# Five more single-use places in the first lap of a weight ring

## The chip, the cores and the metric

The kernel runs on the 8 cores of one Trainium2 chip. The cores do not talk to each other: each computes 64 of the 512 rows of the result, and every core reads the whole stream of weights. The time of a run is that of the slowest core, in device microseconds (us). PE is the tensor engine, DVE the vector engine, ACT the scalar engine, POOL is GpSimd, and SP is the engine whose queue issues every load.

## The reference, cut to what matters

Two layers on a 512 x 1024 input in float32. Layer 0 mixes by sparse attention and a state-space model, layer 1 by a gated mix over chunks; each is followed by a gated feed-forward block.

```
for layer in range(2):
    y = rms_norm(h, gains[layer, 0])
    y = attn_ssm_mixer(y, ...) if layer == 0 else chunked_gmlp(y, ...)
    h = h + rms_norm(y, gains[layer, 1])
    y = (silu(z @ w_gate) * (z @ w_up)) @ w_down      # z = rms_norm(h, gains[layer, 2])
    h = h + rms_norm(y, gains[layer, 3])
```

What matters here is the weights. They are cut into 219 units of 128 x 1024 float32 (512 KB each) that PE uses strictly in order.

## The kernel before

**The stream.** Units are numbered in the order of use: 0 to 30 make the keys, values, queries, compressed blocks, state-space inputs (`U_XBC`, `U_C`, `U_Z`), 31 to 38 the output projection of layer 0 (`U_OUT0`), 39 to 82 gate and up of its feed-forward (`U_GU0`), 83 to 104 its down projection (`U_DN0`), 105 to 120 and 121 to 136 the input of the gated mix (`U_V`, `U_U`), 137 to 152 its output (`U_OUT1`), 153 to 196 and 197 to 218 the second feed-forward (`U_GU1`, `U_DN1`). In the text, "unit 45" is that number. Units 11 to 18, 31 to 42 and 121 to 218 go to PE as they are; of each of the others ACT makes a high part (`whi`, L504) and DVE, or POOL for some, the low part in place (L941, L848), and PE multiplies both.

**The places.** A unit is loaded into a place of 4 KB per partition. `C_RING` has 32 places, the ring. After the first lap its places are filled again in turn: `load` (L429) waits until the counter `unit_used` says that the place's unit was used. From unit 102 on, unit n goes into the place of unit n - 32; the units 70 to 101 follow units 39 to 33 places back, since the first lap is longer than the ring. PE's last matmul of a unit raises that counter. The first lap, `FIRST_LAP`, has 39 places: the 32 of the ring, of which 21 lie under tiles of earlier work and come free one after another, and 7 that are used once or twice before something else takes them: four under the slots for high parts (`W_LATE`), one in the tail of the state-space data (`T_LAST` in the changed code), two under feed-forward tiles (`HID_SLOTS`). A first load into a place that other data held waits for the last reader: the lines `elif u == first_x` and so on, in `load`.

**SP's queue.** SP issues the loads one by one in a written order; a wait holds everything behind it. In the first lap the order is that of the units, but for the four units 39 to 42, which come after unit 51. After unit 65 SP waits for the gated state-space result and loads the first row of gains; units 66 and 67 wait for the last scores, units 68 and 69 for the last but one product of probabilities and values (`pv_done` at `HEADS - 1`). A row of gains also follows unit 82.

**PE's order around the change.** Attention and state-space model up to 166 us, with rows of the output projection between; the last rows of it; a boundary (norm, sum, transposition); 11 chunks of four units of the feed-forward (unit 39 to 82), of which the first takes whole float32 units and the rest high and low parts; 22 rows of the down projection; and so on to the end.

**Other tiles that the change touches.** `mix_at` holds `mixed` and, behind it, `ylo`, the low parts of the stacked input, written by DVE (L1250) after the boundary. Before that, two units of `U_Z` lie in these two places. `tail_at` holds state-space tiles, later `v_t` and `y_whole`. `hid` holds the feed-forward tiles, two of which each chunk writes.

The functions that the diff touches, and what calls them:

Of the kernel before, what the change touches and what calls it, by code (L numbers as in the profile page):

```python
# [16 lines left out]
SEQ = 512  # L17
RMS_EPS, LN_EPS = 1e-6, 1e-5
HEADS, GROUPS, HEAD_DIM = 8, 2, 64
# [7 lines left out]
P = 128  # L27
KT = D_MODEL // P
TT = SEQ // P
# [3 lines left out]
UNIT = 1024  # L33
# [11 lines left out]
U_C = U_XBC + 6  # L45
U_Z = U_C + 2
U_OUT0 = U_Z + 4
U_GU0 = U_OUT0 + KT
# [6 lines left out]
U_END = U_DN1 + FT  # L55
XT_SLOT = 7
W_SLOTS, W_LATE = 6, 4
W_KEPT = W_SLOTS - W_LATE
R_SLOTS = 11
Y_SLOTS, K_SLOTS, X_SLOTS, F_SLOTS, L_SLOTS = 8, 2, 3, 2, 2  # L60
HALF = P // 2
ALL_SLOTS = R_SLOTS + W_KEPT + Y_SLOTS + X_SLOTS + F_SLOTS + L_SLOTS + 2 * K_SLOTS
C_RING = [(U_C + i) % R_SLOTS for i in range(R_SLOTS)] + list(range(R_SLOTS, ALL_SLOTS))
HID_SLOTS, HID_TILES = 2, 8
Y_EARLY = 2 * OWN
FIRST_LAP = (C_RING[:KT] + [ALL_SLOTS + i for i in range(W_LATE)] + C_RING[KT:-K_SLOTS]
             + [ALL_SLOTS + W_LATE] + C_RING[-K_SLOTS:] + [ALL_SLOTS + W_LATE + 1 + i for i in range(HID_SLOTS)])
WHOLE_CHUNKS = 1
U_SPLIT = U_GU0 + 4 * WHOLE_CHUNKS
WARM_START, WARM = 34, 12  # L70
# [38 lines left out]
def raw_slot(u):  # L109
    if u < U_C:  # L110
        return u % R_SLOTS
    i = u - U_OUT0
    if i < 0:
        return ALL_SLOTS + W_LATE + 1 + HID_SLOTS + u - U_C
    return FIRST_LAP[i] if i < len(FIRST_LAP) else C_RING[(i - len(FIRST_LAP)) % len(C_RING)]


def raw_signal(u):

    return ALL_SLOTS + u - U_C if U_C <= u < U_OUT0 else raw_slot(u)  # L120


def raw_count(u):

    return sum(raw_signal(v) == raw_signal(u) for v in range(u + 1))


def slot_before(u):

    earlier = [v for v in range(u) if raw_slot(v) == raw_slot(u)]  # L130
    return earlier[-1] if earlier else None


def build(nc, x, x_cols, gains, stream, cols, w2, ln_w, ln_b, w_s, key_pad, out):
# [10 lines left out]
    base = [16512 // 4]  # L145

    def at(name, shape, dt=f32, where=None):

        size = int(np.prod(shape[1:])) * (2 if dt is bf16 else 4)
        if where is None:  # L150
            where = base[0]
            base[0] += -(-size // 32) * 8
            assert base[0] * 4 <= 229344, (name, base[0] * 4)
        return nc.alloc_sbuf_tensor_at(name, list(shape), dt, offset=where * 4)
# [18 lines left out]
    mix_at = base[0]  # L173
# [3 lines left out]
    unit_at = [base[0] + i * UNIT for i in range(R_SLOTS)]  # L177
# [9 lines left out]
    f_at = base[0]  # L187
# [8 lines left out]
    tail_at = base[0]  # L196
# [11 lines left out]
    blk = at("blk", [P, 2, 16, 2 * N_CMP], where=x_at)  # L208
    dec, Mt = at("dec", [P, HEADS, P], where=hn_at), at("Mt", [P, HEADS, P], where=hn_at + HEADS * P)
    pad0 = at("pad0", [P, SEQ], where=base[0] + 2 * SEQ)  # L210
    prob, probT = at("prob", [P, 3, SEQ]), at("probT", [P, 2, SEQ])
    vN = at("vN", [P, TT, 256])
    rstd_row = at("rstd_row", [P, SEQ])
    late_end = base[0]
# [25 lines left out]
    hid_at = base[0]  # L240
# [13 lines left out]
    vstat, vmv = at("vstat", [P, 4, 6]), at("vmv", [P, 8])  # L254
    assert base[0] <= k_at
    unit_at += [w_at + i * UNIT for i in range(W_KEPT, W_SLOTS)] + [tail_at + UNIT] + [hid_at + 2 * (FT - HID_TILES) * P + i * UNIT for i in range(HID_SLOTS)]
    unit_at += [tail_at + UNIT, tail_at, f_at, f_at + UNIT, mix_at, mix_at + UNIT]
    assert 2 * HID_TILES * P == HID_SLOTS * UNIT and unit_at[ALL_SLOTS + W_LATE + 1] >= late_end
    raw_tiles = [at(f"raw{i}", [P, UNIT], where=where) for i, where in enumerate(unit_at)]
    low_tiles = [at(f"low{i}", [P, UNIT], f32r, where=where) for i, where in enumerate(unit_at)]  # L260

# [1 line left out]
    with ctx:  # L263
        ps = ctx.enter_context(nc.psum_tensor("ps", [P, 8, 512], f32))

        def sem(name):
            return ctx.enter_context(nc.semaphore(name))


        raw_loaded = [sem(f"raw_loaded{i}") for i in range(ALL_SLOTS + W_LATE + 1 + HID_SLOTS)]  # L270
# [122 lines left out]

        @block.sync
        def _(sp):
            first_y = U_OUT0 + R_SLOTS + W_LATE
            first_x = U_OUT0 + R_SLOTS + W_SLOTS + Y_SLOTS
            first_f = first_x + X_SLOTS + K_SLOTS
            first_l = first_f + F_SLOTS
            second_keys = first_l + L_SLOTS + 1  # L400

            def load(u):
                s = raw_slot(u)
                before = slot_before(u)
                if before is not None:
                    sp.wait_ge(unit_used, before + 1)
                elif u == U_C:
                    sp.wait_ge(sq_summed, 1)
                elif u == first_y:
                    sp.wait_ge(unit_used, U_C)  # L410
                elif u == first_y + 2 * (TT // 2):
                    sp.wait_ge(unit_used, U_Z)
                elif u == U_GU0:
                    sp.wait_ge(unit_used, U_OUT0)
                elif u == first_x:
                    sp.wait_ge(ssm_mm, SSM_CB)
                elif u == first_x + X_SLOTS:
                    sp.wait_ge(qk_done, HEADS)
                elif u == first_f:
                    sp.wait_ge(ssm_mm, SSM_STATE)  # L420
                    sp.wait_ge(xdt_done, 2)
                elif u == first_l:
                    sp.wait_ge(ssm_mm, SSM_DIAG)
                elif u == second_keys:
                    sp.wait_ge(qk_done, 2 * HEADS)
                elif u == second_keys + K_SLOTS:
                    sp.wait_ge(biased, 2 * HEADS)
                    sp.wait_ge(pv_done, HEADS - 1)
                sp.dma_start(raw_tiles[s][:], stream[u]).then_inc(raw_loaded[raw_signal(u)], 16)  # L429

            def gain(layer, k):

                row = gains[layer, k:k + 1, :]
                if layer:
                    sp.dma_start(rows_gained[0:1, :], row).then_inc(gain_loaded, 16)
                else:
                    sp.dma_start(rows_gained[:], row.broadcast_to([P, D_MODEL])).then_inc(gain_loaded, 16)

            sp.dma_start(cols_t[:], cols[:, :]).then_inc(cols_loaded, 16)
            load(U_KC)  # L440
            for i in range(KT // 2):
                sp.dma_start(xT[:, 2 * i:2 * i + 2, :].rearrange("p k n -> p (k n)"),
                             x_cols[i]).then_inc(xt_loaded[i], 16)
                if i == 0:
                    load(U_KC + 1)
            for u in range(U_VV, U_KS):
                load(u)
            for u in range(U_KS, XT_SLOT):
                load(u)
            sp.dma_start(pad0[:], key_pad[0:1, :].broadcast_to([P, SEQ])).then_inc(pad_loaded, 16)  # L450
            sp.wait_ge(whole_lo_done, KT)
            sp.wait_ge(sq_done, KT)
            for u in range(XT_SLOT, R_SLOTS):
                load(u)
            sp.dma_start(w2s[:].rearrange("p y k d -> p (y k) d"),
                         w2[0].rearrange("y (k p) d -> p (y k) d", p=P)).then_inc(w2_loaded, 16)
            first_turn = U_OUT0 + len(FIRST_LAP)
            for u in (*range(R_SLOTS, U_GU0), *range(U_SPLIT, first_y + Y_EARLY), *range(U_GU0, U_SPLIT),
                      *range(first_y + Y_EARLY, first_turn)):
                if u == U_C:  # L460
                    sp.dma_start(h[:], x[:, :]).then_inc(x_loaded, 16)
                load(u)
                if u == second_keys - 1:
                    sp.wait_ge(y_gated, 1)
                    gain(0, 1)
            ends = (U_DN0, U_OUT1, U_DN1)
            u = first_turn
            for m in range(3):
                while u < ends[m]:
                    load(u)  # L470
                    u += 1
                    if u == U_U + 4:
                        sp.wait_ge(t_tr, FC)
                        for q in range(4):
                            sp.dma_start(lnw[32 * q:32 * q + 1, :], ln_w[0:1, 512 * q:512 * q + 512]).then_inc(lnw_loaded, 16)
                sp.wait_ge(h_done, m + 1)
                if m == 1:

                    sp.dma_start(ws[:].rearrange("p g t -> p (g t)"), w_s[:, :]).then_inc(ws_loaded, 16)
                    sp.wait_ge(hsq_done, 2)  # L480
                    sp.dma_start(lnb_row[:], ln_b[0:1, :]).then_inc(lnb_loaded, 16)
                layer, post = divmod(m + 1, 2)
                gain(layer, 1 if post == 0 else 3)
            while u < U_END:
                load(u)
                u += 1
            for hf in range(2):
                sp.wait_ge(final_done, 1)
                sp.dma_start(out[:, 512 * hf:512 * hf + 512], h[HALF * hf:HALF * hf + HALF, 0:512]).then_inc(out_written, 16)
            sp.wait_ge(out_written, 32)  # L490
# [1574 lines left out]
```

## Time and profile before

| | |
|---|---|
| three runs, us | 427.83, 428.38, 443.06; median 428.38 |
| the profiled execution | 429.08 us |
| its spans, cores 0 to 7 | 422.6, 424.4, 424.2, 423.5, 425.4, 426.1, 422.3, 426.3 us |
| granted clock, cores 0 to 7 | 0.987 to 0.998 |
| core 7: PE, DVE, ACT, POOL busy | 398.2, 241.6, 196.1, 49.9 us |
| moved by DMA | 120.20 MB, mean 282 GB/s |

The profile is of core 7, the slowest. The profiled execution took 429.08 us, its span from the first to the last instruction is 426.3 us; 2.8 us lie around it. Times in the rows are counted from the start of the span.

### The profile page before, as it was taken

The page shows a single profiled execution, that of the slowest core. Times are in us where ns is not written, and L with a number is a line of the kernel's source. Part 1 is how long each engine was busy: PE and PEld are TensorE (multiplying, and loading weights), DVE is VectorE, ACT ScalarE, POOL GpSimd, SP SyncE. Part 2 cuts the span into 40 slices and gives each one's busy share as a digit, 9 for nine tenths or more (in the row PEclk, how much of TensorE's full clock was granted, in tenths as well). Part 3 has the DMA queues.
Part 4 walks back from the last instruction along what each step waited for, and adds up shares of the span by engine and source line. Part 5 has one row for each costly group of instructions (what it writes and reads, how often), then busy time and mean ns, then how long its engine had stood idle before and what let it go on. Part 6 is the DMA issues. An engine that isn't in the chain of part 4 may idle for free.

```text
span 426.3 us, 5538 instructions; the slowest of 8 cores (422.3 to 426.3 us)
## 1 busy us (share of the span) xinstructions
PE 398.2 (93%) x2056; PEld 265.3 (62%) x2056; DVE 241.6 (57%) x394; ACT 196.1 (46%) x326; POOL 49.9 (12%) x56
## 2 busy tenths in 40 slices
PE   6999999999899899999999999999999999998763
PEld 5799857788778665588888788777533343331110
DVE  1774997979956830699999998797310030000001
ACT  3662458412376542778777877875302030101000
POOL 0005029624213100100000000120000010000000
PEclk9699999999999999999999999999999999999998
DMA  7949589972969979579999999999999999999991
GB/s 196 319 144 291 169 253 302 338 261 61 334 187 294 326 231 281 213 231 309 294 319 335 336 326 321 319 338 331 309 332 316 351 323 325 319 339 332 327 310 35
DMA packets 33705, 120.20 MB, mean 282 GB/s; under 512 B 4231, under 2 KB 4359, under 8 KB 33677
## 3 DMA queue, kind: packets, MB, share of 16 engines
q1 hardware_dynamic: 33678, 119.85, 87.4%
q8 instruction: 16, 0.26, 0.3%
q14 instruction: 11, 0.09, 0.2%
HBM read 119.57 MB, written 0.26 MB: 281 GB/s over the span
## 4 chain that ended last, share of the span: by engine, by line
PE 62%; issue 19%; DVE 13%; ACT 3%; DMA 2%; SPq 0%; POOLq 0%; POOL 0%; DVEq 0%; ACTq 0%
PE ps L1569 8%; PE ps L1562 7%; PE ps L1571 7%; PE ps L1570 7%; PE ps L1575 5%; DVE low L941 3%; DMA xT<-in_x_cols 2%; PE ps L1418 2%; PE ps L1408 2%; PE ps L1410 2%; PE ps L1409 2%; PE ps L1489 2%; PE ps L1419 2%; PE ps L1420 2%; DVE conv_acc L1088 2%
## 5 line engine op out<-in xcount | busy, mean ns | idle before, releaser
L941 DVE TENSOR_TENSOR low<-raw,whi 128x1024 fp32r<-128x1024 f32 x89 | 105.6, 1231 | 17.5 <-ACT whi L504 16.5
L504 ACT ACTIVATE whi<-raw 128x1024 fp32r<-128x1024 f32 x101 | 101.9, 1055 | 14.6 <-DMA raw<-in_stream 9.1
L1562 PE MATMUL ps<-raw,y_own 128*64 128x512 f32 x240 | 53.9, 596 | 0.9 <-DVE y_own L1287 0.9
L1569 PE MATMUL ps<-whi,yhi 128*128 128x512 f32 x112 | 45.6, 407 | 1.9 <-DVE low L941 1.5
L1571 PE MATMUL ps<-whi,ylo 128*128 128x512 f32 x112 | 43.8, 391 | 0.0
L1570 PE MATMUL ps<-low,yhi 128*128 128x512 f32 x112 | 43.8, 391 | 0.0
L839 POOL TENSOR_TENSOR rst<-stat,half 128x1 f32<-128x1 f32 x9 | 5.9, 657 | 260.5 <-DVE stat L1234 117.7
L1562 PEld LDWEIGHTS ps<-raw,y_own 128*64 128x64 f32 x240 | 16.5, 137 | 31.1 <-issue 30.7
L848 POOL TENSOR_TENSOR low<-raw,whi 128x1024 fp32r<-128x1024 f32 x12 | 28.5, 2398 | 41.0 <-ACT whi L504 41.0
L1562 PE MATMUL ps<-raw,hid_own 128*64 128x512 f32 x88 | 23.7, 611 | 9.0 <-DMA raw<-in_stream 8.9
L1408 PE MATMUL ps<-whole_hi,whi 128*128 128x512 f32 (+1 forms) x80 | 30.0, 374 | 0.5 <-DVE conv_acc L1088 0.5
L1410 PE MATMUL ps<-whole_hi,low 128*128 128x512 f32 (+1 forms) x80 | 29.5, 368 | 0.0
L1409 PE MATMUL ps<-whole_lo,whi 128*128 128x512 f32 (+1 forms) x80 | 29.4, 368 | 0.0
L1273 DVE TENSOR_TENSOR rows_gained<-ps,rows_gained 128x512 f32<-128x512 f32 x2 | 1.4, 691 | 49.3 <-ACT junk L512 49.3
L1569 PEld LDWEIGHTS ps<-whi,yhi 128*128 128x128 f32 x112 | 21.0, 188 | 9.4 <-DVE low L941 3.6
L1571 PEld LDWEIGHTS ps<-whi,ylo 128*128 128x128 f32 x112 | 21.0, 188 | 4.6
L1570 PEld LDWEIGHTS ps<-low,yhi 128*128 128x128 f32 x112 | 21.0, 188 | 3.8
L1562 PEld LDWEIGHTS ps<-raw,hid_own 128*64 128x64 f32 x88 | 5.0, 134 | 27.7 <-issue 26.9
L512 ACT ACTIVATE junk<-ps 128x512 bf16<-128x512 f32 x6 | 3.6, 598 | 39.9 <-PE ps L1562 36.3
L1338 DVE SCALAR_TENSOR_TENSOR prod<-ps,rst,act_out 128x256 f32<-128x256 f32 x5 | 2.4, 484 | 33.4 <-ACT act_out L786 33.4
L1418 PE MATMUL ps<-whi,whole_hi 128*128 128x288 f32 (+1 forms) x48 | 16.1, 335 | 2.5 <-DVE conv_acc L1088 1.5
L1569 PE MATMUL ps<-whi,hid 128*128 128x512 f32 x44 | 17.3, 394 | 0.1
(295 smaller groups left out, 684.9 us busy)
## 6 DMA issues: line engine op xcount, KB each, us to landing
raw<-in_stream SPq DMA_DIRECT2D x219, 512.0 KB, 11.7
xT<-in_x_cols SPq DMA_DIRECT2D x4, 512.0 KB, 10.9
rows_gained<-in_gains SPq DMA_DIRECT2D x2, 512.0 KB
h<-in_x SPq DMA_DIRECT2D x1, 512.0 KB, 10.3
ws<-in_w_s SPq DMA_DIRECT2D x1, 512.0 KB, 10.9
pad<-in_key_pad SPq DMA_DIRECT2D x1, 256.0 KB, 16.0
out_h<-h SPq DMA_DIRECT2D x2, 128.0 KB, 2.3
cols_t<-in_cols SPq DMA_DIRECT2D x1, 134.0 KB, 2.3
```

What stands on the lines that cost most here:

```text
L504: nc.scalar.activation(whi[:, hi_slot(k), :], raw_tiles[raw_slot(k)][:], ACT.Copy).then_inc(hi_done, 1)
L848: nc.gpsimd.tensor_tensor(low_tiles[raw_slot(k)][:], raw_tiles[raw_slot(k)][:], whi[:, hi_slot(k), :].bitcast(f32), ALU.subtract).then_inc ...
L941: V_.tensor_tensor(low_tiles[raw_slot(k)][:], raw_tiles[raw_slot(k)][:], whi[:, s, :].bitcast(f32), ALU.subtract).then_inc(lo_done, 1)
L1408: T.matmul(out_ps, w_hi, y_hi, start=(kt == 0), stop=False)
L1409: T.matmul(out_ps, w_hi, y_lo, start=False, stop=False)
L1410: last = T.matmul(out_ps, w_lo, y_hi, start=False, stop=(kt == KT - 1))
L1418: T.matmul(out_ps, whole_hi[:, t, kt, :], w_hi, start=(kt == 0), stop=False)
L1562: last = T.matmul(ps[HALF * hf:HALF * hf + HALF, bank, :], operands[hf], raw_tiles[raw_slot(k)][:, 512 * hf:512 * hf + 512], start=first, ...
L1569: T.matmul(o, y[0], w_hi, start=first, stop=False)
L1570: T.matmul(o, y[0], w_lo, start=False, stop=False)
L1571: return T.matmul(o, y[1], w_hi, start=False, stop=last_k)
L1575: return T.matmul(o, y, raw_tiles[raw_slot(k)][:, c], start=first, stop=last_k)
```

## The change

Nothing that is computed changes, and no byte of the stream. The last unit of `U_Z` (unit 30) moves from behind `mixed` to the place of `probT`. Five places are added to the first lap, each used once: `Y_LOW` (under `ylo`) for unit 37, `T_FIRST` (under the state-space tail) for unit 38, and three `HID_MID` places under feed-forward tiles for units 45, 52 and 58. So the first lap has 44 places, the ring turns from unit 75 on, and from unit 105 on unit n goes into the place of unit n - 32. The order in which SP fills the first lap is now `BY_RELEASE`, that in which places come free: `Y_LOW` as the 7th, `T_FIRST` behind `T_LAST`, and `HID_LAST` and `HID_MID` at the end, the latter behind a wait for the last product of probabilities and values (`pv_done` at `HEADS`). The other units move up: ring places that held units 37, 38, 45, 52, 58 hold the next ones. The five places have no semaphores of their own; they raise those of the four `W_LATE` places, and in the first lap SP waits, ahead of a load, until the load before it on the same semaphore has landed.

```diff
--- before.py
+++ after.py
@@ -63,8 +63,21 @@
 C_RING = [(U_C + i) % R_SLOTS for i in range(R_SLOTS)] + list(range(R_SLOTS, ALL_SLOTS))
 HID_SLOTS, HID_TILES = 2, 8
 Y_EARLY = 2 * OWN
-FIRST_LAP = (C_RING[:KT] + [ALL_SLOTS + i for i in range(W_LATE)] + C_RING[KT:-K_SLOTS]
-             + [ALL_SLOTS + W_LATE] + C_RING[-K_SLOTS:] + [ALL_SLOTS + W_LATE + 1 + i for i in range(HID_SLOTS)])
+W_PLACES = [ALL_SLOTS + i for i in range(W_LATE)]
+T_LAST = ALL_SLOTS + W_LATE
+HID_LAST = [T_LAST + 1 + i for i in range(HID_SLOTS)]
+T_FIRST = HID_LAST[-1] + 1 + U_OUT0 - U_C
+HID_MID = [T_FIRST + 1 + i for i in range(3)]
+Y_LOW = HID_MID[-1] + 1
+FIXED = {6: Y_LOW, 7: T_FIRST, **dict(zip(range(KT, KT + W_LATE), W_PLACES)), **dict(zip((14, 21, 27), HID_MID))}
+TURNING = C_RING[:-K_SLOTS] + HID_LAST + [T_LAST] + C_RING[-K_SLOTS:]
+FIRST_LAP = []
+while len(FIRST_LAP) < len(FIXED) + len(TURNING):
+    FIRST_LAP.append(FIXED[len(FIRST_LAP)] if len(FIRST_LAP) in FIXED else TURNING[sum(s in TURNING for s in FIRST_LAP)])
+BY_RELEASE = (C_RING[:6] + [Y_LOW] + C_RING[6:R_SLOTS + Y_EARLY] + W_PLACES + C_RING[R_SLOTS + Y_EARLY:-K_SLOTS]
+              + [T_LAST, T_FIRST] + C_RING[-K_SLOTS:] + HID_LAST + HID_MID)
+FIRST_LOADS = [U_OUT0 + FIRST_LAP.index(s) for s in BY_RELEASE]
+U_TURN = U_OUT0 + len(FIRST_LAP)
 WHOLE_CHUNKS = 1
 U_SPLIT = U_GU0 + 4 * WHOLE_CHUNKS
 WARM_START, WARM = 34, 12
@@ -111,18 +124,24 @@
         return u % R_SLOTS
     i = u - U_OUT0
     if i < 0:
-        return ALL_SLOTS + W_LATE + 1 + HID_SLOTS + u - U_C
+        return HID_LAST[-1] + 1 + u - U_C
     return FIRST_LAP[i] if i < len(FIRST_LAP) else C_RING[(i - len(FIRST_LAP)) % len(C_RING)]
 
 
 def raw_signal(u):
 
-    return ALL_SLOTS + u - U_C if U_C <= u < U_OUT0 else raw_slot(u)
+    if U_C <= u < U_OUT0:
+        return ALL_SLOTS + u - U_C
+    s = raw_slot(u)
+    return s if s < T_FIRST else W_PLACES[(s - T_FIRST) % W_LATE]
 
 
 def raw_count(u):
 
-    return sum(raw_signal(v) == raw_signal(u) for v in range(u + 1))
+    def turn(v):
+        return U_OUT0 + FIRST_LOADS.index(v) if U_OUT0 <= v < U_TURN else v
+
+    return sum(raw_signal(v) == raw_signal(u) and turn(v) <= turn(u) for v in range(U_END))
 
 
 def slot_before(u):
@@ -208,7 +227,9 @@
     blk = at("blk", [P, 2, 16, 2 * N_CMP], where=x_at)
     dec, Mt = at("dec", [P, HEADS, P], where=hn_at), at("Mt", [P, HEADS, P], where=hn_at + HEADS * P)
     pad0 = at("pad0", [P, SEQ], where=base[0] + 2 * SEQ)
-    prob, probT = at("prob", [P, 3, SEQ]), at("probT", [P, 2, SEQ])
+    prob = at("prob", [P, 3, SEQ])
+    probt_at = base[0]
+    probT = at("probT", [P, 2, SEQ])
     vN = at("vN", [P, TT, 256])
     rstd_row = at("rstd_row", [P, SEQ])
     late_end = base[0]
@@ -254,8 +275,10 @@
     vstat, vmv = at("vstat", [P, 4, 6]), at("vmv", [P, 8])
     assert base[0] <= k_at
     unit_at += [w_at + i * UNIT for i in range(W_KEPT, W_SLOTS)] + [tail_at + UNIT] + [hid_at + 2 * (FT - HID_TILES) * P + i * UNIT for i in range(HID_SLOTS)]
-    unit_at += [tail_at + UNIT, tail_at, f_at, f_at + UNIT, mix_at, mix_at + UNIT]
-    assert 2 * HID_TILES * P == HID_SLOTS * UNIT and unit_at[ALL_SLOTS + W_LATE + 1] >= late_end
+    unit_at += [tail_at + UNIT, tail_at, f_at, f_at + UNIT, mix_at, probt_at]
+    unit_at += [tail_at] + [hid_at + 2 * P * j for j in (2, 6, 10)] + [mix_at + UNIT]
+    assert len(unit_at) == Y_LOW + 1
+    assert 2 * HID_TILES * P == HID_SLOTS * UNIT and unit_at[HID_LAST[0]] >= late_end
     raw_tiles = [at(f"raw{i}", [P, UNIT], where=where) for i, where in enumerate(unit_at)]
     low_tiles = [at(f"low{i}", [P, UNIT], f32r, where=where) for i, where in enumerate(unit_at)]
 
@@ -393,11 +416,9 @@
 
         @block.sync
         def _(sp):
-            first_y = U_OUT0 + R_SLOTS + W_LATE
-            first_x = U_OUT0 + R_SLOTS + W_SLOTS + Y_SLOTS
+            first_x = R_SLOTS + W_KEPT + Y_SLOTS
             first_f = first_x + X_SLOTS + K_SLOTS
             first_l = first_f + F_SLOTS
-            second_keys = first_l + L_SLOTS + 1
 
             def load(u):
                 s = raw_slot(u)
@@ -406,26 +427,30 @@
                     sp.wait_ge(unit_used, before + 1)
                 elif u == U_C:
                     sp.wait_ge(sq_summed, 1)
-                elif u == first_y:
+                elif s == R_SLOTS:
                     sp.wait_ge(unit_used, U_C)
-                elif u == first_y + 2 * (TT // 2):
+                elif s == R_SLOTS + 2 * (TT // 2):
                     sp.wait_ge(unit_used, U_Z)
-                elif u == U_GU0:
+                elif s == W_PLACES[0]:
                     sp.wait_ge(unit_used, U_OUT0)
-                elif u == first_x:
+                elif s == first_x:
                     sp.wait_ge(ssm_mm, SSM_CB)
-                elif u == first_x + X_SLOTS:
+                elif s == first_x + X_SLOTS:
                     sp.wait_ge(qk_done, HEADS)
-                elif u == first_f:
+                elif s == first_f:
                     sp.wait_ge(ssm_mm, SSM_STATE)
                     sp.wait_ge(xdt_done, 2)
-                elif u == first_l:
+                elif s == first_l:
                     sp.wait_ge(ssm_mm, SSM_DIAG)
-                elif u == second_keys:
+                elif s == ALL_SLOTS - K_SLOTS:
                     sp.wait_ge(qk_done, 2 * HEADS)
-                elif u == second_keys + K_SLOTS:
+                elif s == HID_LAST[0]:
                     sp.wait_ge(biased, 2 * HEADS)
                     sp.wait_ge(pv_done, HEADS - 1)
+                elif s == HID_MID[0]:
+                    sp.wait_ge(pv_done, HEADS)
+                if U_OUT0 <= u < U_TURN and raw_count(u) > 1:
+                    sp.wait_ge(raw_loaded[raw_signal(u)], 16 * (raw_count(u) - 1))
                 sp.dma_start(raw_tiles[s][:], stream[u]).then_inc(raw_loaded[raw_signal(u)], 16)
 
             def gain(layer, k):
@@ -454,17 +479,15 @@
                 load(u)
             sp.dma_start(w2s[:].rearrange("p y k d -> p (y k) d"),
                          w2[0].rearrange("y (k p) d -> p (y k) d", p=P)).then_inc(w2_loaded, 16)
-            first_turn = U_OUT0 + len(FIRST_LAP)
-            for u in (*range(R_SLOTS, U_GU0), *range(U_SPLIT, first_y + Y_EARLY), *range(U_GU0, U_SPLIT),
-                      *range(first_y + Y_EARLY, first_turn)):
+            for u in (*range(R_SLOTS, U_OUT0), *FIRST_LOADS):
                 if u == U_C:
                     sp.dma_start(h[:], x[:, :]).then_inc(x_loaded, 16)
                 load(u)
-                if u == second_keys - 1:
+                if raw_slot(u) == T_FIRST:
                     sp.wait_ge(y_gated, 1)
                     gain(0, 1)
             ends = (U_DN0, U_OUT1, U_DN1)
-            u = first_turn
+            u = U_TURN
             for m in range(3):
                 while u < ends[m]:
                     load(u)
```

## Rows read from the trace of the kernel before

**Rows 1.** The page, its slices of the span (40 equal ones, 10.7 us each).

```profile
DMA  7949589972969979579999999999999999999991
GB/s 196 319 144 291 169 253 302 338 261 61 334 187 294 326 231 281 213 231 309 294 319 335 336 326 321 319 338 331 309 332 316 351 323 325 319 339 332 327 310 35
```

**Rows 2.** Stretches: start:end, length, busy of PE, PEld, DVE, ACT, POOL; clock; DMA.

```profile
93.00:108.00 15.00, 14.44 (x79) 12.07 (x77) 14.44 (x25) 3.77 (x7) 4.80 (x2) 1.00 0.29 92
156.00:162.00 6.00, 6.00 (x36) 3.37 (x35) 0.00 (x0) 1.17 (x2) 0.00 (x0) 1.00 0.47 177
...
178.00:186.00 8.00, 8.00 (x33) 5.52 (x32) 8.00 (x8) 6.42 (x8) 0.00 (x0) 1.00 0.37 83
...
200.00:220.00 20.00, 20.00 (x92) 16.21 (x91) 18.68 (x21) 16.03 (x22) 0.00 (x0) 1.00 1.00 299
220.00:300.00 80.00, 77.79 (x357) 62.31 (x356) 69.63 (x77) 59.39 (x76) 4.54 (x4) 1.00 1.00 330
...
386.00:416.00 30.00, 21.47 (x82) 4.56 (x82) 0.48 (x1) 1.67 (x4) 0.00 (x0) 1.00 0.97 319
```

**Rows 3.** Waits of PE from 380 to 426 us: total, times, longest (us).

```profile
PE ps L1562 <- DMA raw<-in_stream: 8.9, 19, 1.0
```

**Rows 4.** Loads issued 276 to 401 us: ns of issue, first and last; issue to landing.

```profile
L429 SPq DMA_DIRECT2D raw<-in_stream x82: 327/399/4937, 276.8 to 400.3; - x82
...
DMA to landing us min/median/max: 8.6/17.8/22.3
```

**Rows 5.** Timeline of the end, PE's and SP's rows: start, us, what.

```profile
418.91 1.08 PE L1562 MATMUL ps<-raw,hid_own 128*64 128x512 f32 x4 [0.15 <-DMA raw<-in_stream]
...
423.02 1.16 SPq L489 DMA_DIRECT2D out_h<-h  x2
```

**Rows 6.** SP's own waits, whole span: total, times, longest (us).

```profile
SPq L429 <- PE ps L1571: 93.3, 72, 11.9
...
SPq L428 <- PE ps L1539: 6.7, 1, 6.7
```

**Rows 7.** Loads issued 225 to 275 us, as rows 4.

```profile
L429 SPq DMA_DIRECT2D raw<-in_stream x32: 327/328/583, 225.5 to 269.3; - x32
...
DMA to landing us min/median/max: 8.7/11.1/14.8
```

**Rows 8.** Loads issued 90 to 101 us (units 43, 44), as rows 4.

```profile
L429 SPq DMA_DIRECT2D raw<-in_stream x2: 327/327/327, 90.8 to 98.1; - x2
...
DMA to landing us min/median/max: 3.2/3.3/3.4
```

**Rows 9.** DMA issues near 141.2 us, unit 65 the later: count, size, median to landing.

```profile
raw<-in_stream SPq DMA_DIRECT2D x2, 512.0 KB, 14.1
```

**Rows 10.** The timeline from 155 to 192 us, rows of PE, DVE and ACT.

```profile
164.98 1.09 PE L1533 MATMUL ps<-probT,vN 128*64 128x128 f32 x16
166.00 3.70 PE L1575 MATMUL ps<-raw,mixed 128*128 128x512 f32 x8
...
168.82 0.69 DVE L1236 TENSOR_TENSOR rows_gained<-ps,rows_gained 128x512 f32<-128x512 f32 x1 [14.38 <-ACT junk L512]
...
177.66 2.95 ACT L504 ACTIVATE whi<-raw 128x1024 fp32r<-128x1024 f32 x3
```

**Rows 11.** SP's timeline, 158 to 171 us: the nine loads from unit 69.

```profile
158.00 12.06 SPq L429 DMA_DIRECT2D raw<-in_stream  x9
```

**Rows 12.** DMA issue of 158.0 us (unit 69), as rows 9.

```profile
raw<-in_stream SPq DMA_DIRECT2D x1, 512.0 KB, 6.5
```

**Rows 13.** Loads issued 182 to 187 us (units 78 to 81), as rows 4.

```profile
L429 SPq DMA_DIRECT2D raw<-in_stream x4: 328/328/328, 182.0 to 186.4; - x4
...
DMA to landing us min/median/max: 3.7/5.3/5.5
```

**Rows 14.** The issue of 169.7 us (unit 77), as rows 9.

```profile
raw<-in_stream SPq DMA_DIRECT2D x1, 512.0 KB, 8.7
```

**Rows 15.** Loads issued 189 to 225 us (units 83 to 104), as rows 4.

```profile
L429 SPq DMA_DIRECT2D raw<-in_stream x22: 327/328/371, 189.1 to 223.8; - x22
...
DMA to landing us min/median/max: 8.0/10.4/12.7
```

## The prediction

> **What bounds the kernel now.** Read the slices first [rows 1]: in the second half of the span the DMA engines are at 9 tenths in every slice and move 302 to 351 GB/s; in the first half there are holes. By stretches [rows 2], the DMA share is 0.29 from 93 to 108 us, 0.47 from 156 to 162 and 0.37 from 178 to 186, then 1.00 from 200 on. PE is busy there too, so which of the two sets the end is read from the last stretch: from 386 to 416 us PE is busy 21.5 of 30.0 us, and it waits for loads 19 times, 8.9 us in all [rows 2, 3]. The last load is issued at 400.3 us [rows 4], and PE's last weight matmuls, 418.9 us, wait for it; out goes the result at 423.0 [rows 5]. So the stream ends the kernel. A unit of 524 KB at the 330 GB/s of 220 to 300 us is 1.59 us.
>
> Then SP's waits [rows 6]: 93.3 us in 72 waits for PE to leave a place. Loads are late because places are full, but that costs nothing while the DMA engines have others in hand. From 225 us on every load lands 8.7 us or more after its issue, 8.6 or more from 276 on [rows 4, 7], against 3.2 to 3.4 for one that finds the queue empty [rows 8]. So from about 200 us on there is always a backlog of several units; the holes lie ahead of that. The end can only move by what is moved in those holes.
>
> **The change part by part.** *Nothing on the engines.* No instruction of PE, DVE, ACT or POOL is added. The move of unit 30 costs nothing: probabilities are transposed on PE behind that unit's matmuls, so the first write into `probT` was behind them already; if not, ACT would wait there.
>
> *Unit 37 in `Y_LOW`* has no reader to wait for and goes out one place earlier. The places behind it carry the next units at their old times. It is one unit, 1.6 us, in the hole from 93 to 108 us [rows 2].
>
> *Unit 38 in `T_FIRST`* goes out right behind unit 65, at 141.2 + 0.4 us. Unit 65 is the later of two whose median is 14.1 us to landing [rows 9], so it lands near 156 and unit 38 near 158, in time for its rows, whose stretch begins at 166.0 [rows 10]: 8 us of cover. Behind it the row of gains moves by 1.6 us; DVE wants it at 168.8 [rows 10].
>
> *Units 45, 52, 58 in `HID_MID`.* This is an added wait, for the last product of values: 164.98 + 1.09 = 166.1 us [rows 10]. Behind it on SP stand these three and the refills of six places that before went out among nine loads from 158.0 to 170.1 us [rows 11]. The DMA queue runs dry: unit 69, issued at 158.0, landed at 164.5 [rows 12]; what takes its turn lands at about 164.7, with the unit 38 ahead partly in the hole of 156 to 162. A first unit issued at 166.1 lands at 169.3 to 171.5, by 3.2 to 5.4 us (empty queue or some in it [rows 8, 13]). The other eight at 1.59 us end at 182 to 184. Before, the batch ended at 169.7 + 8.7 = 178.4 [rows 14], and then came the hole to 182.0, when the chunk's first unit leaves a place [rows 13]. So the new wait only moves a hole. ACT wants unit 45 as the third copy from 177.66, near 179.6 [rows 10]: 8 us of cover.
>
> *The lead at 182 us.* Before, units 0 to 77 are issued by then: 78. After, 0 to 80: 81. That is three, not five, because the places of units 37 and 38 now hold 43 and 44 and come free at 182 us and later, not at 169. Three units are 3 x 1.59 = 4.8 us. Up to unit 104 each load is released at the old time or sooner, and the old latencies there are 8.0 us and more [rows 15], of which the lead leaves 3.2, so most of it is kept.
>
> *The lead at unit 105.* From there on unit n follows unit n - 32 in both kernels. Its place is left by unit 73, at 225.5 us in both, since PE, not the stream, sets that pace. The load took 8.7 us before [rows 7]; after, it can't land sooner than a load with little ahead of it. The bounds are 3.2 us (empty queue [rows 8]), which would allow 5.5 and so the whole lead of 4.8, and some 8 us (the backlog is what keeps the engines fed), which would allow nearly nothing. The nearest row is that of 182 to 187 us: the same chunks, the same release every 1.4 us, one or two units ahead, median 5.3 [rows 13]. I take 5.3: 8.7 - 5.3 = **3.4 us** are left of the lead.
>
> The Trainium skill (DMA: Bandwidth & Descriptors, Anatomy of one DMA) gives about 2.0 us fixed plus bytes over 436 GB/s, on another issuing path; for 524 KB that is an estimate of 3.2 us. The lone loads [rows 8] agree, those with one ahead [rows 13] take 2 us more; by the rule alone the gain would be the full 4.8, 423.6 us, which lies inside the forecast's own range.
>
> *From 105 to the end.* The smallest later latency is 8.6 us [rows 4]; 3.4 less is 5.2, still at the 5.3, so 0.1 at most is lost. At the end PE's 8.9 us of waits for loads [rows 3] have room for 3.4. SP's extra waits in the first lap are for loads 12 to 22 places earlier in its queue, and the 14.1 us of [rows 9] are some 9 units, so these have landed; an issue takes SP 0.33 us [rows 7] against 1.59 of DMA, so it is not the bound even if each wait cost as much again.
>
> **The sum.** Against its own time: 429.1 - 3.4 = 425.7 us. That execution is 0.7 above the median of the runs, so the forecast is 428.4 - 3.4 = **425.0 us**, within 422.8 (4.8, and 0.8 of spread) and 427 (1.4).
>
> **The rivals.**
>
> *The backlog was needed.* For: from 200 to 220 us the engines show a share of 1.00 at only 299 GB/s [rows 2], 1.75 us a unit, with fewer units queued than at the end. If loads keep to that with a short queue, each of the first twelve from unit 105 gives back 0.16 us, 1.9 in all, or the whole lead is gone: 426.9 to 428.4. Against: four loads in a row with one or two ahead came at 5.3.
>
> *All five count.* Five units at 1.59 us are 8.0: 420.4. It needs unit 105 on PE earlier, or a landing 0.7 us after the issue. Nothing in the rows frees PE earlier; what speaks for it is only that 8.0 is less than the 8.9 of [rows 3].
>
> *The added wait bites.* If unit 45 lands after 179.6 us, the second chunk and all uses behind it move by the excess, and so do the releases. Were its latency as long as the worst of the last stage, 22.3 us [rows 4], it would land at 188.4, 8.8 late; unit 105 would be issued at 234.3 and land at 239.6, against 225.5 + 8.7 = 234.2, so the end is 5.4 later: 433.8. It decides from 13.5 us of latency on (179.6 - 166.1), and costs more than it brings from 3.4 us beyond that. Against: at 166 us the queue is empty.
>
> *It does not do what it says* is half of the forecast: of five places, the ring takes back two at 182 us and 1.4 us more at unit 105.
>
> **How the numbers follow.** Forecast 0.66; backlog 0.20; all five 0.08; the wait 0.06. The range reaches from below the full lead (422.0) to no change (428.4), leaving out the wait and most of all five. A measurement of this kernel tells about 2% from no change, 8.6 us. None of the forecast's or the backlog's cases reaches that, all five is just short of it, with spread 0.04; the wait passes it from 12 us beyond the cover, 0.02. So within 2%: 0.94.
>
> **What would show it.** In the changed kernel: the hole of 178 to 186 us smaller and a new one of 165 to 168; load 81 issued at about 182.0; unit 105 issued at 225.5 as before but landing after about 5.3 us, not 8.7; the smallest latency past 276 us near 5.2; the last load some 3.4 us sooner, with PE's waits for loads at the end down to about 5.5 us. Wrong would be: unit 105 issued at another time, ACT waiting for unit 45 at 179 us, or PE waiting for unit 38 at 166.

## The result

| | before | after |
|---|---|---|
| median of 6 runs each, us | 428.11 | 425.38 |
| profiled execution, us | 429.1 | 425.57 |
| its span, slowest core, us | 426.3 | 423.5 |

The ratio is 0.9935 (95% interval 0.9913 to 0.9958): 2.8 us sooner, between 1.8 and 3.7. One of the six runs of each kernel was in a slow state (443.06 and 443.15 us), and the ratio leaves it out. The forecast was 425.0 us in a range of 422.0 to 428.4 (422.8 to 427 beside the sum).

The windows of after, core 7 (columns as in [rows 2]: stretch, its length, PE, PEld, DVE, ACT and POOL busy, granted clock, DMA share, GB/s):

```profile
93.00:108.00 15.00, 14.43 (x82) 12.20 (x81) 14.37 (x25) 4.49 (x8) 4.79 (x2) 1.00 0.37 116
156.00:162.00 6.00, 6.00 (x28) 2.98 (x24) 0.00 (x0) 1.17 (x2) 0.00 (x0) 1.00 0.81 277
162.00:166.00 4.00, 4.00 (x24) 2.10 (x23) 0.00 (x0) 0.27 (x1) 0.00 (x0) 1.00 0.11 45
166.00:170.00 4.00, 4.00 (x18) 2.34 (x17) 0.97 (x3) 1.67 (x5) 0.04 (x1) 1.00 0.65 175
178.00:186.00 8.00, 8.00 (x34) 5.87 (x33) 7.80 (x9) 6.02 (x8) 0.00 (x0) 1.00 0.88 289
186.00:190.00 4.00, 4.00 (x20) 3.24 (x19) 3.38 (x4) 4.00 (x6) 0.00 (x0) 1.00 0.99 201
...
220.00:300.00 80.00, 77.81 (x360) 62.41 (x360) 69.62 (x77) 59.35 (x76) 5.46 (x4) 1.00 0.99 319
386.00:416.00 30.00, 22.21 (x88) 4.94 (x84) 0.33 (x1) 1.03 (x3) 0.00 (x0) 1.00 0.90 301
```

Beside [rows 2], the share of 178 to 186 us has gone from 0.37 to 0.88, that of 156 to 162 from 0.47 to 0.81 and that of 93 to 108 from 0.29 to 0.37; a new hole lies at 162 to 166, share 0.11, where SP stands at the added wait.

The loads of after at the points that the prediction named, in order of time (issue of the first and the last, us; issue to landing below each, the lines between left out): unit 45 behind the added wait, unit 81, unit 105, units 106 to 109, and all from 276 us on.

```profile
L454 SPq DMA_DIRECT2D raw<-in_stream x1: 328/328/328, 165.4 to 165.4; - x1
DMA to landing us min/median/max: 5.4/5.4/5.4
...
L454 SPq DMA_DIRECT2D raw<-in_stream x1: 327/327/327, 181.3 to 181.3; - x1
DMA to landing us min/median/max: 4.6/4.6/4.6
...
L454 SPq DMA_DIRECT2D raw<-in_stream x1: 328/328/328, 224.9 to 224.9; - x1
DMA to landing us min/median/max: 4.9/4.9/4.9
...
L454 SPq DMA_DIRECT2D raw<-in_stream x4: 327/328/328, 226.3 to 230.7; - x4
DMA to landing us min/median/max: 7.4/7.6/7.7
...
L454 SPq DMA_DIRECT2D raw<-in_stream x82: 327/328/3356, 276.2 to 397.4; - x82
DMA to landing us min/median/max: 7.3/16.2/20.4
```

The waits of PE for loads at the end, and of SP where the added wait stands (who waits, for whom, us, times, mean):

```profile
PE ps L1585 <- DMA raw<-in_stream: 7.6, 14, 1.1
...
SPq L454 <- PE ps L1594: 92.8, 69, 9.8
SPq L454 <- PE ps L1556: 7.6, 1, 7.6
```

The timeline of after at two places that the added loads could have stopped, and at its end (start, length, operation, idle time before in brackets):

```profile
165.26 3.70 PE L1598 MATMUL ps<-raw,mixed 128*128 128x512 f32 x8
...
176.92 2.94 ACT L527 ACTIVATE whi<-raw 128x1024 fp32r<-128x1024 f32 x3
...
416.09 1.08 PE L1585 MATMUL ps<-raw,hid_own 128*64 128x512 f32 x4 [0.16 <-DMA raw<-in_stream]
```

PE takes unit 38's rows at 165.26, and ACT makes three copies in a row from 176.92 on, of which unit 45 is the third, at 178.8. Neither has idle time before it: the added wait of 7.6 us on SP stops no engine. The last weight matmuls begin at 416.1 us, 2.8 sooner than in [rows 5].

**Where the time came from.** The unit that lands next, followed through both traces (mean of the eight cores in the profiled executions; "sooner" is before less after):

| unit | lands before, us | lands after, us | sooner |
|---|---|---|---|
| 81 | 190.7 | 184.6 | 6.1 |
| 104 | 230.8 | 226.0 | 4.8 |
| 105 | 232.5 | 228.0 | 4.5 |
| 106 | 234.0 | 231.1 | 2.9 |
| 110 | 240.3 | 238.0 | 2.2 |
| 152 | 310.4 | 308.0 | 2.3 |
| 218 (last) | 416.8 | 414.0 | 2.8 |

In every core 81 units are issued when the ring reopens (at 178.7 to 181.3 us), against 78. The 4.8 us of three units hold up to unit 104. Unit 105 is issued at the same time in both kernels (223.7 and 223.6 us), and within the next few units the lead is cut to some 2 to 3 us: from unit 105 to 106 it falls in every core, by 0.7 to 2.7. The means stand for one execution of each kernel, in which single cores differ widely: at unit 110 the lead is between -0.9 and 5.8 us.

### The profile page after: what moved, and what is told of

Read it like the earlier page. It is cut to its first block, busy times and chain, and to the rows that moved or that the text cites. A ratio compares the mean times of both kernels' runs of the same rounds, so it can differ in the third digit from the quotient of the medians.

```text
span 423.5 us, 5551 instructions; the slowest of 8 cores (419.6 to 423.5 us)
## 1 busy us (share of the span) xinstructions
PE 395.6 (93%) x2056; PEld 264.0 (62%) x2056; DVE 243.8 (58%) x394; ACT 195.9 (46%) x326; POOL 50.8 (12%) x56
## 4 chain that ended last, share of the span: by engine, by line
PE 62%; issue 18%; DVE 13%; ACT 3%; DMA 2%; SPq 0%; POOLq 0%; POOL 0%; DVEq 0%; ACTq 0%
PE ps L1592 8%; PE ps L1585 8%; PE ps L1594 7%; PE ps L1593 7%; PE ps L1598 5%; DVE low L964 3%; DMA xT<-in_x_cols 2%; PE ps L1441 2%; PE ps L1431 2%; PE ps L1433 2%; PE ps L1432 2%; PE ps L1512 2%; PE ps L1442 2%; PE ps L1443 2%; DVE conv_acc L1111 2%
```

## The experiments

The theory: the stream ends the kernel; the gain is the number of units issued ahead when the ring reopens, three, cut where a place is refilled at PE's pace. The rivals: the holes filled in the first lap count in bytes (so each of the five places counts), or the added wait costs something that the gain hides. Each kernel is compared with the kernel before on the same chip: the median of its runs, and the ratio with its 95% interval in brackets. The experiments form three groups on three chips, where the kernel before takes 427.8 (the five places and the added wait), 423.8 (where the lead is lost) and 423.9 us (both caps). The diffs are against the changed kernel.

**Which of the five places count.** The changed kernel again, then two parts of it alone.

> The changed kernel itself, on the chip of the next three, so that they can be set against it. Every theory: 2.5 to 3 us under the kernel before, a ratio of 0.993 to 0.995; unit 105 lands some 5 us after its issue at about 225 us.

Measured: 426.54 us, ratio 0.9961 (0.9935 to 0.9987). That is 1.7 us by the ratio, less than expected, though the interval reaches into the expected ratios.

*Only `Y_LOW` and `T_FIRST`:*

```diff
-FIXED = {6: Y_LOW, 7: T_FIRST, **dict(zip(range(KT, KT + W_LATE), W_PLACES)), **dict(zip((14, 21, 27), HID_MID))}
+FIXED = {6: Y_LOW, 7: T_FIRST, **dict(zip(range(KT, KT + W_LATE), W_PLACES))}
...
-              + [T_LAST, T_FIRST] + C_RING[-K_SLOTS:] + HID_LAST + HID_MID)
+              + [T_LAST, T_FIRST] + C_RING[-K_SLOTS:] + HID_LAST)
```

> Only Y_LOW and T_FIRST are kept; the three HID_MID places and their wait are gone. Theory of the lead at 182 us: the places of units 37 and 38 now hold 43 and 44 and come free 13 us later, so 78 units are issued by 182 us as in the kernel before: no lead, the time of the kernel before, ratio 0.999 to 1.001, and the hole ahead of 182 us is longer. Rival, every place counts for itself: two units of 1.59 us sooner, 3.2 us under the kernel before, ratio 0.9925.

Measured: 427.63 us, ratio 0.9989 (0.9961 to 1.0016): no gain that could be told, and 3.2 us, the rival's, lies outside. The windows of its slowest core:

```profile
162.00:166.00 4.00, 4.00 (x19) 1.81 (x19) 0.00 (x0) 0.00 (x0) 0.00 (x0) 1.00 1.01 321
178.00:186.00 8.00, 8.00 (x32) 5.35 (x31) 7.78 (x8) 6.85 (x9) 0.06 (x1) 1.00 0.24 71
```

Two units more are fetched early, but they only leave a deeper hole at 178 to 186 us, 0.24 against the 0.37 of [rows 2] (0.41 against 0.53 as means of the cores): 78 units are issued when the ring reopens, as before. A hole filled ahead of a full ring is a hole dug later.

*Only the three `HID_MID`:*

```diff
-FIXED = {6: Y_LOW, 7: T_FIRST, **dict(zip(range(KT, KT + W_LATE), W_PLACES)), **dict(zip((14, 21, 27), HID_MID))}
+FIXED = {**dict(zip(range(KT, KT + W_LATE), W_PLACES)), **dict(zip((14, 21, 27), HID_MID))}
...
-BY_RELEASE = (C_RING[:6] + [Y_LOW] + C_RING[6:R_SLOTS + Y_EARLY] + W_PLACES + C_RING[R_SLOTS + Y_EARLY:-K_SLOTS]
-              + [T_LAST, T_FIRST] + C_RING[-K_SLOTS:] + HID_LAST + HID_MID)
+BY_RELEASE = (C_RING[:R_SLOTS + Y_EARLY] + W_PLACES + C_RING[R_SLOTS + Y_EARLY:-K_SLOTS]
+              + [T_LAST] + C_RING[-K_SLOTS:] + HID_LAST + HID_MID)
...
-                if raw_slot(u) == T_FIRST:
+                if raw_slot(u) == T_LAST:
```

(The last two lines keep the wait for the gated result and the row of gains where they were.)

> Only the three HID_MID places with their wait are kept; Y_LOW and T_FIRST are gone. Theory of the lead at 182 us: 81 units are issued by then as with all five, so the time is that of the changed kernel, ratio to the kernel before 0.993 to 0.995. Rival, every place counts for itself: three fifths of its gain, 1.6 us, ratio 0.996.

Measured: 426.58 us, ratio 0.9957 (0.9927 to 0.9988): by the medians what all five bring, within 0.1 us. 81 units are issued when the ring reopens. Its slowest core:

```profile
162.00:166.00 4.00, 4.00 (x24) 1.91 (x22) 0.00 (x0) 0.27 (x1) 0.00 (x0) 1.00 0.00 0
178.00:186.00 8.00, 8.00 (x33) 5.74 (x32) 8.00 (x9) 6.04 (x9) 0.00 (x0) 1.00 0.98 315
```

The times alone would not tell this from three fifths of the gain: the ratio that the rival gave, 0.996, is as near. The landings tell it. The last unit lands at 414.5 us with all five places, at 414.5 with the three and at 417.1 with the two (one execution each on this chip, means of the cores). If each place counted for a fifth, the three would land it 1.7 us behind the five (two thirds of the 2.6 us between the two and the five).

**The added wait.** The first five refills of the ring go out ahead of the three loads that wait for the last product of values:

```diff
-            for u in (*range(R_SLOTS, U_OUT0), *FIRST_LOADS):
+            for u in (*range(R_SLOTS, U_OUT0), *FIRST_LOADS[:-3], *range(U_TURN, U_TURN + 5), *FIRST_LOADS[-3:]):
...
-            u = U_TURN
+            u = U_TURN + 5
```

> The changed kernel, but the first five refills of the ring (units 75 to 79, whose places are free by 165 us) go ahead of the three loads that wait for the last product of values. Theory: the wait only moves a hole. The DMA engines work from 162 to 166 us, and are idle as long ahead of 182 us instead, with 81 units issued by then as before: the time of the changed kernel within 0.7 us. Rival, the added wait costs lead: the hole of 162 to 169 us comes back as 2 to 4 us less.

Measured: 426.12 us, ratio 0.9953 (0.9928 to 0.9979), 0.4 us from the changed kernel, as expected, and well inside both intervals. Its slowest core:

```profile
162.00:166.00 4.00, 4.00 (x24) 2.21 (x24) 0.00 (x0) 0.95 (x3) 0.00 (x0) 1.00 1.00 329
178.00:186.00 8.00, 8.00 (x38) 6.56 (x37) 7.22 (x9) 6.09 (x9) 0.00 (x0) 1.00 0.63 145
```

The hole of 162 to 166 us is gone and one at 178 to 186 is back. The wait moves a hole; it costs nothing that these runs can tell.

**Where the lead is lost.** From unit 105 on each unit goes into a place that PE leaves at its own pace. If that is the cap, a stream made 5.6 us shorter ahead of it brings nothing, and the same cut behind it counts. Units 96 to 99, or 160 to 163, load 128 of 1,024 columns:

```diff
-                sp.dma_start(raw_tiles[s][:], stream[u]).then_inc(raw_loaded[raw_signal(u)], 16)
+                w = 128 if u in range(96, 100) else UNIT
+                sp.dma_start(raw_tiles[s][:, 0:w], stream[u][:, 0:w]).then_inc(raw_loaded[raw_signal(u)], 16)
...
-                nc.scalar.activation(whi[:, hi_slot(k), :], raw_tiles[raw_slot(k)][:], ACT.Copy).then_inc(hi_done, 1)
+                w = 128 if k in range(96, 100) else UNIT
+                nc.scalar.activation(whi[:, hi_slot(k), 0:w], raw_tiles[raw_slot(k)][:, 0:w], ACT.Copy).then_inc(hi_done, 1)
```

(DVE's low parts likewise; for 160 to 163 the load alone, with `range(160, 164)`. These kernels leave out the rest of the four units: PE multiplies what lay in the place before, so its work is the same and the result is not.)

> The changed kernel with units 96 to 99 cut to an eighth: 128 of 1024 columns are loaded and split, PE multiplies what lay there before. That takes 4 x 7/8 x 1.59 = 5.6 us of transfers out of the stretch ahead of unit 105. Theory, the ring caps the lead at unit 105 (released by PE's use of unit 73, whatever the stream does): 105 is still issued near 225 us and lands 3.2 to 5 us later, and those behind it 5 us after their issue instead of 7.5, so 0.5 to 2.5 us under the changed kernel. Rival, only the bytes count: 5.6 us under it.

> The changed kernel with units 160 to 163 (second feed-forward, used as they are) cut to an eighth, PE multiplying what lay there before: the same 5.6 us of transfers, taken out behind the last tight place of the ring (units 153 to 156). Theory of the cap: nothing caps the lead any more, and PE's waits for loads at the end, 7.6 us in the changed kernel, have room for it: 5 to 5.6 us under the changed kernel. If units 96 to 99 bring as much, there is no cap; if this brings little, the end is PE's and not the stream's.

Measured: ahead of the cap 424.18 us, ratio 1.0003 (0.9988 to 1.0019): no gain over the kernel before. Behind it 419.36 us, 0.9907 (0.9879 to 0.9935): 3.9 us under the kernel before. The changed kernel alone did not run on this chip, so both figures hold its own gain too. Set against each other, the two kernels are 4.8 us apart by the medians, and their last units land some 4 us apart (411.6 and 407.7, means of the cores). Both bring less than expected (0.5 to 2.5 and 5 to 5.6 us under the changed kernel), but the cut counts behind the cap and not ahead of it, as the theory has it. With the cut ahead, unit 99 lands at 212.4 us (mean of the cores), 4.7 sooner than in its twin, unit 104 at 222.9 instead of 224.8, and units 105 and 110 at 227.0 and 237.2, where the twin has 227.2 and 237.2. The whole cut is gone in six units, more than half of it by unit 104: units 100 to 104 too are issued as PE leaves places, unit 104 at 217.6 us where the twin has 217.5. With the cut behind, the waits of PE for loads past 380 us are all but gone (second row; the first is of the cut ahead), which agrees with part of the 5.6 us bringing nothing more:

```profile
PE ps L1588 <- DMA raw<-in_stream: 4.7, 12, 1.0
...
PE ps L1586 <- DMA raw<-in_stream: 1.5, 5, 0.8
```

*The cap at 105 eased.* Units 81 and 106 take places of single use that are free by then, so that the places of the ring serve later units, by one unit from 82 on and by two from 107 on:

```diff
+SECOND = {81: T_FIRST, 106: T_LAST}
...
-    return FIRST_LAP[i] if i < len(FIRST_LAP) else C_RING[(i - len(FIRST_LAP)) % len(C_RING)]
+    if i < len(FIRST_LAP):
+        return FIRST_LAP[i]
+    if u in SECOND:
+        return SECOND[u]
+    return C_RING[(i - len(FIRST_LAP) - sum(v < u for v in SECOND)) % len(C_RING)]
...
-                    sp.wait_ge(unit_used, before + 1)
+                    sp.wait_ge(unit_used, U_SPLIT + 1 if u in SECOND and s == T_FIRST else before + 1)
```

> The changed kernel in full, with two of its single-use places used a second time: T_FIRST for unit 81 (free when unit 43 was used) and T_LAST for unit 106 (free when unit 72 was used). Refills from 107 on are released up to two uses, 2.7 us, sooner. Theory of the cap at units 105 to 110: the lead of 3.8 us at unit 104 is no longer cut to some 2.3, so 0.5 to 1.5 us under the changed kernel. Rival, the lead is lost elsewhere (the engines' rate with a short queue): the time of the changed kernel.

> The second uses together with units 96 to 99 cut to an eighth, as in the kernel with those cut alone. Theory of the cap: refills from 107 on come two uses sooner, so of the 5.6 us some 2.7 more come through than without the second uses: 2 to 3 us under that kernel. Rival, only the bytes count: no difference between the two, both 5.6 us under the changed kernel.

Measured: 423.05 us, ratio 0.9987 (0.9967 to 1.0006), and with units 96 to 99 short as well 423.65, 0.9994 (0.9973 to 1.0015). Neither can be told from the kernel before (the changed kernel itself did not run on this chip), and the two kernels with short units are 0.5 us apart where 2 to 3 were expected. Against the kernel with units 160 to 163 short, which up to there is the changed kernel, unit 105 is issued at 217.4 us instead of 223.3 (means of the cores), and unit 110 lands at 234.2 instead of 237.2, unit 136 at 275.8 instead of 278.8: the first cap is eased by 3.0 us. Unit 152 lands at 304.5 instead of 305.8 and unit 153 at 307.0 instead of 307.7: of the 3.0 us 0.7 are left. There is a second cap. The loads of the eased kernel's slowest core, 224 to 235 us and 300 to 312 us:

```profile
L459 SPq DMA_DIRECT2D raw<-in_stream x7: 327/328/328, 225.2 to 233.7; - x7
DMA to landing us min/median/max: 7.0/7.9/9.1
...
L459 SPq DMA_DIRECT2D raw<-in_stream x7: 327/328/472, 304.0 to 311.3; - x7
DMA to landing us min/median/max: 4.7/6.0/9.1
```

At 300 to 312 us (units 153 and on) half of the loads land within 4.7 to 6.0 us of their issue: there the lead has met the pace at which PE leaves places once more. What the first cap took before is now taken between 136 and 153.

**Both caps.** On a third chip: the kernel before once more (one execution, 422.42 us), the changed kernel, one with six long-free places for units 153 to 158, and one with both (five runs).

```diff
+SECOND = {81: T_FIRST, 106: T_LAST, **dict(zip(range(153, 159), W_PLACES + [Y_LOW, HID_LAST[-1] + 1 + U_Z + 2 - U_C]))}
+FREED = {81: U_GU0 + 5, **dict.fromkeys(range(153, 159), U_U)}
+OWN_SIGNAL = dict(zip((157, 158), HID_LAST))
...
-                    sp.wait_ge(unit_used, before + 1)
+                    sp.wait_ge(unit_used, FREED[u] if u in SECOND and u in FREED else before + 1)
```

(`raw_slot` as above; `raw_signal` gives units 157 and 158 those of `OWN_SIGNAL`. The late places alone leave 81 and 106 out of `SECOND`.)

> The kernel before, looked at once on the chip of the next three. Theory of the cap: the changed kernel's gain is what the latencies of this kernel at units 105 to 110 and at 153 to 156 have above some 5 us, whichever is less. On the first chip these were 8.7 and 8.6 us. On a chip that streams faster they are smaller here, and so is the gain.

> The changed kernel on the chip of the next two. Every theory: 1 to 3 us under the kernel before, a ratio of 0.993 to 0.998.

> The changed kernel with only the six late places for units 153 to 158. Theory of two caps: the lead is cut to about the same at units 105 to 110 as in the changed kernel, so the second place eased alone brings 0 to 1.2 us. If it brings as much as both together, only the second cap counts.

> The changed kernel in full with both tight places of the ring eased: T_FIRST and T_LAST hold units 81 and 106 a second time, and six places that are free once the gated mix's input is done (four under high parts, the stacked input's high and low parts; unit 120 used) hold units 153 to 158. Theory of two caps: with both eased the lead gets through to the end, 1.5 to 3.5 us under the changed kernel. Rival, the stream's own rate takes it back: within 0.7 us of the changed kernel.

Measured:

| kernel | median, us | ratio to before | interval |
|---|---|---|---|
| changed kernel | 423.50 | 0.9986 | 0.9967 to 1.0006 |
| six late places | 421.94 | 0.9956 | 0.9935 to 0.9976 |
| both | 419.67 | 0.9916 | 0.9891 to 0.9940 |

The loads of 300 to 312 us in the slowest core of the changed kernel, of the one with late places, and of the one with both:

```profile
L454 SPq DMA_DIRECT2D raw<-in_stream x8: 328/328/796, 303.3 to 311.5; - x8
DMA to landing us min/median/max: 5.2/6.2/9.4
```

```profile
L463 SPq DMA_DIRECT2D raw<-in_stream x9: 328/328/612, 299.8 to 310.3; - x9
DMA to landing us min/median/max: 15.2/16.3/18.1
```

```profile
L463 SPq DMA_DIRECT2D raw<-in_stream x8: 328/328/328, 301.5 to 309.6; - x8
DMA to landing us min/median/max: 14.1/15.0/16.7
```

With places to spare at 153 the queue does not run short there: in the same window 14 us and more lie between issue and landing instead of 5 to 9, and unit 153 itself lands 10.1 us after its issue with the late places alone and 9.1 with both, instead of 4.6 (means of the cores). The late places alone bring 1.6 us against the changed kernel by the medians, more than the 0 to 1.2 expected, but the two intervals overlap; with the first cap eased too it is 3.8 us (1.5 to 3.5 expected), and those intervals stand apart. The easing of the first cap, which by itself could not be told from no gain, brings 2.3 us by the medians once the second is eased, with intervals that overlap a little. The kernel with both leaves out nothing and is faster than the kernel before and the changed one.

On this chip the change itself brings 0.6 us or nothing, where 1 to 3 were expected. The kernel before streams faster here: from the landing of unit 152 to the last it takes 103.9 us, against 106.4 in the profiled execution of [rows 1] (means of the cores, one execution each). The smallest latency past unit 105 is 7.0 against 8.8 us (mean of the cores' smallest). Here it is that of unit 153 or 156 in every core, there that of a unit from 106 to 110 in all cores but one. So less of a lead fits through the second cap: the changed kernel is 3.4 us ahead of the kernel before at unit 152 and 1.6 at the last unit, where on the chip of the result it was 2.3 and 2.8 (profiled executions). That a faster stream makes the gain smaller agrees with the table, but no run changed the speed of the stream by itself.

## Why the prediction was right, point by point

- **What bounds the kernel: held.** A cut of the stream behind the caps puts the end 3.9 us under the kernel before, and 4.8 under the kernel with the same cut ahead of them, with the engines' work as it was.
- **Three units, not five: held.** 81 against 78 are issued when the ring reopens; the two places that add nothing to that count bring no time that could be told, and the three that do land the last unit where all five do. The rival in which all five count (420.4 us) falls with that.
- **4.8 us of lead to unit 104: held**, 4.8 as the mean of the cores, 3.8 in core 7.
- **The added wait costs nothing: held.** Unit 45 was issued at 165.4 us (166.1 expected), took 5.4 us to land (3.2 to 5.4 expected) and was there 8 us before ACT wanted it. With the refills ahead of the wait the time can't be told from that of the changed kernel. The new hole lies at 162 to 166 us, where the prediction had 165 to 168.
- **The cap at unit 105: right in its place, wrong in its size.** Unit 105 was issued at 224.9 us in core 7 (225.5 expected) and landed 4.9 later (5.3 expected). But the term "8.7 - 5.3 = 3.4 left" took 5.3 as what every load in a row can do, from four loads of one core [rows 13]. In the same kernel units 80 to 82 take 5.6, 6.2 and 6.6 us as means of the cores. The four behind unit 105 took 7.4 to 7.7 us in core 7 and 6.2 to 6.5 as means of the cores, against 9.0 to 9.5 before. So the smallest latency past 276 us is 7.3 in core 7, not 5.2, and of the lead 2.2 to 3.2 us are left at units 106 to 110, not 3.4. PE's waits at the end are 7.6 us, not 5.5; as means of the cores they fall from 8.9 to 7.3, 1.6 where the last unit lands 2.8 sooner, and the rows do not show where the other 1.2 went. The rival of the needed backlog, by which 1.9 us more would go than the forecast allowed, came true in part: up to 1.2 more went. The Trainium skill's rule for one load (DMA: Bandwidth & Descriptors, Anatomy of one DMA), by which nothing would be lost at the cap, disagrees with these rows: 3.2 us is what a lone load takes, not one of a row.
- **"From 105 to the end 0.1 at most is lost": right on the chip of the result, wrong as a rule.** There the lead at unit 152 is that at unit 110, and the change brings 2.8 us. On a chip where the kernel before streams 2% faster the units from 153 on take part of the lead as well, and the same change brings 0.6. The prediction looked for the smallest latency past 276 us and found 8.6, but did not ask whether that margin belongs to the kernel or to the speed of one chip's stream.
- **What was luck.** By the ratios the same change brought 2.8 us in the result and 1.7 and 0.6 in the two repeats (the intervals of the first two overlap, those of the first and the last do not). That the result came within 0.6 us of the 3.4 owes something to the chip. In core 7, whose rows the sum used, the lead fell to 1.0 us at unit 110 and stood at 2.8 again at the last unit. And a range that ends at no change would have held a gain of nothing.
- **A misreading that changes nothing:** the slices of the second half of the span [rows 1] move 309 to 351 GB/s, not 302 to 351, and the last one, behind the last load, is all but idle.

## What to carry to other kernels

In this kernel a place that is used once is worth only the loads that it puts ahead of the moment when the ring reopens; filling an idle stretch of the DMA engines ahead of that moment moves the idle time and nothing else. A lead is then kept only as far as the tightest refill: look along the stream for each stretch in which the time from issue to landing is smallest, since that, less what a load takes in a short queue, is all that can pass; read the latter over all cores, and allow for a chip that streams faster. When one such place has been eased without gain, look for the next one before giving up: here, by the medians, the second easing alone brings 1.6 us, the first alone nothing that could be told, and both together 3.8.

## What the runs showed of the hardware

Loads of 524 KB that are issued one by one, each some 1.4 us after the last as a place comes free, take longer than a lone one, which lands in 3.2 [rows 8]. In core 7 the first of the row lands in 4.9 us and the next four in 7.4 to 7.7; over the eight cores these four take 4.8 to 7.7. The DMA engines' share is 0.91 to 0.94 in core 7 there, at 302 and 303 GB/s. As means of the cores the stretch from 225 to 235 us shows 0.92 and 282 GB/s, and in the kernel before, with more loads under way, 1.00 and 332. Windows of after, 225 to 235 us:

```profile
225.00:230.00 5.00, 5.00 (x24) 4.07 (x23) 4.54 (x6) 3.72 (x6) 0.00 (x0) 1.00 0.91 302
230.00:235.00 5.00, 5.00 (x25) 4.03 (x24) 4.55 (x7) 3.72 (x6) 0.00 (x0) 1.00 0.94 303
```

From 186 to 190 us the engines of core 7 show a share of 0.99 at only 201 GB/s (windows in the result); in cores 3 to 6 it is 182 to 221 GB/s at 0.90 to 0.95, in cores 0 to 2 261 to 381. The row of gains that is broadcast to all partitions was issued at 183.0 in core 7, just ahead of that stretch; no run took it out, so that it is the cause is not shown. And the kernel before took 423.8 and 423.9 us on two chips where it took 427.8 on another.
